# Three more slots for the weight ring of a hybrid encoder block, on eight cores

### What is the reference?

```python
def trunk(x, mem, params):
    for l in range(DEPTH):          # DEPTH = 1, D_MODEL = 1024, 512 tokens per request, float32
        x = x + mixer_block(x, ...)
        x = x + cross_attention(x, mem, ...)
        x = x + swiglu_ffn(x, ...)
    return rms_norm(x, norm_final)

def mixer_block(x, ...):
    proj = rms_norm(x, norm_mix) @ w_in       # -> q, k, v, z, xbc, dt_raw, gate_raw
    y_attn = windowed_gqa(q, k, v, attn_sink) @ w_br_attn
    y_ssm = ssd_branch(xbc, z, dt_raw, ...) @ w_br_ssm      # conv, two scans, gated RMSNorm
    gates = sigmoid(gate_raw)
    merged = gates[..., :D_MODEL] * y_attn + gates[..., D_MODEL:] * y_ssm
    return merged @ w_out

def cross_attention(x, mem, ...):             # 256 memory tokens, 4 heads
    q = rms_norm(x, norm_cross) @ w_q
    k, v = split(rms_norm(mem, norm_mem) @ w_kv)
    return softmax(q @ k.T / 16) @ v @ w_o

def swiglu_ffn(x, ...):                       # FFN_HIDDEN = 2816
    gu = rms_norm(x, norm_ffn) @ w_gate_up
    return (silu(gu[..., :FFN_HIDDEN]) * gu[..., FFN_HIDDEN:]) @ w_down
```

### Which lines change?

The places of three buffers that are dead after the scan stage become ring slots: the SSM gain row joins at the unit `mem` (after the last use of that row), the turned y at `mk 3` (after the last branch product), the gates at `wq 2` (after the merged rows are turned). The four slots of the tokens join at the unit `gu 1 0` and still wait for the cross-attention. A slot that joins is put at the head of the line, so the order in which slots are taken changes. So from the memory stage the ring has six slots, then seven, eight, and in the FFN twelve in place of nine. The loads of two gain rows move behind later units: the FFN row from ahead of `wc 0` to ahead of `wc 2`, the final row from ahead of `gu 2 0` to ahead of `gu 6 0`.

```diff
-GROWS = U["gu", 0, 0] + 1
-SLOT, BEFORE = [], []
+JOINS = {U["mem",]: ("gain", [NR_RAW]), U["mk", 3]: ("turned_y", [NR_RAW + 1]),
+         U["wq", 2]: ("gates", [NR_RAW + 2]), U["gu", 1, 0]: ("tokens", list(range(NR_RAW + 3, NR_RAW + 3 + NR_MORE)))}
+SLOT, BEFORE, JOINED = [], [], {}
+_queue, _last = list(range(NR_RAW)), {}
 for _u in range(NU):
-    if _u < GROWS:
-        SLOT.append(_u % NR_RAW)
-        BEFORE.append(_u - NR_RAW if _u >= NR_RAW else None)
-    elif _u < GROWS + NR_MORE:
-        SLOT.append(NR_RAW + _u - GROWS)
-        BEFORE.append(None)
-    else:
-        BEFORE.append(_u - NR_RAW - NR_MORE)
-        SLOT.append(SLOT[BEFORE[-1]])
+    if _u in JOINS:
+        JOINED[_u] = JOINS[_u][0]
+        _queue = JOINS[_u][1] + _queue
+    _s = _queue.pop(0)
+    SLOT.append(_s)
+    BEFORE.append(_last.get(_s))
+    _last[_s] = _u
+    _queue.append(_s)
...
-    m.gain_ssm = sb("gain_ssm", [P, 2 * D])
+    late = Region(nc, ctx, "late", 3 * UW)
+    m.gain_ssm, m.gates = late.take(2 * D), late.take(2 * D)
+    m.yt_hi, m.yt_lo = late.take(2, XT, P, split=True), late.take(2, XT, P, split=True)
+    late.again()
+    gain_slot, gate_slot, turned_slot = [late.take(UW) for _ in range(3)]
+    m.raw += [gain_slot, turned_slot, gate_slot]
...
     def unit(u):
         if BEFORE[u] is not None:
             sp.wait_ge(sem["w_used"], BEFORE[u] + 1)
-        elif u == GROWS:
-
+        if JOINED.get(u) == "gain":
+            sp.wait_ge(sem["y_gained"], GROUPS)
+        elif JOINED.get(u) == "turned_y":
+            sp.wait_ge(sem["w_used"], U["wb", GROUPS - 1, 1] + 1)
+        elif JOINED.get(u) == "gates":
+            sp.wait_ge(sem["turn_done"], TURN["merged", 1] + 1)
+        elif JOINED.get(u) == "tokens":
             sp.wait_ge(sem["co_done"], 2)
...
-        U["wc", 0]: [lambda: load_gain("g_ffn", 2)], U["gu", 2, 0]: [lambda: load_gain("g_final", 4)],
+        U["wc", 2]: [lambda: load_gain("g_ffn", 2)], U["gu", 6, 0]: [lambda: load_gain("g_final", 4)],
```

More of the change, by code:

```diff
@@ L220, in open_core @@
     m.ss = sb("ss", [P, 3, 16])
-    m.gain_ssm = sb("gain_ssm", [P, 2 * D])
+    late = Region(nc, ctx, "late", 3 * UW)
[4 more added lines that the diff above has]
+    m.raw += [gain_slot, turned_slot, gate_slot]
+    late.again()
+    gain_slot, gate_slot, turned_slot = [late.take(UW, split=True) for _ in range(3)]
+    m.w_lo += [gain_slot, turned_slot, gate_slot]
     m.q_t = sb("q_t", [P, KT, P], F32R)
-    m.gates = sb("gates", [P, 2 * D])
     m.rstd = m.gates[:, 0:SEQ]
@@ L228, in open_core @@
     m.y, m.zs = sb("y", [P, 2, GW]), sb("zs", [P, GW])
-    m.yt_hi, m.yt_lo = sb("yt_hi", [P, 2, XT, P], F32R), sb("yt_lo", [P, 2, XT, P], F32R)
     r = Region(nc, ctx, "tokens", 2 * KT * SEQ)
@@ L1912, in build @@
         sem = {n: nc.alloc_semaphore(name=n) for n in SEM_NAMES}
-        landed = [nc.alloc_semaphore(name=f"w_landed{r}") for r in range(NR_RAW + NR_MORE)]
+        landed = [nc.alloc_semaphore(name=f"w_landed{r}") for r in range(NR_RAW + 3 + NR_MORE)]
         x_landed = [nc.alloc_semaphore(name=f"x_landed{s}") for s in range(SLOTS)]
```

### Where does the old version spend its time?

How to read it: one execution, slowest core, us unless ns; L and a number is a source line. 1 busy time by engine, 2 the same in 40 slices (tenths; PEclk the granted TensorE clock), 3 DMA queues, 4 the chain that set the end, 5 groups by cost and what they waited for, 6 DMA issues and landing times.

```text
span 601.9 us, 6792 instructions; the slowest of 8 cores (587.6 to 601.9 us)
## 1 busy us (share of the span) xinstructions
PE 527.4 (88%) x2611; PEld 422.9 (70%) x2611; DVE 447.3 (74%) x453; ACT 351.7 (58%) x408; POOL 126.2 (21%) x152
## 2 busy tenths in 40 slices
PE   1998889977898799867799899989988989999995
PEld 1676677765677676755687688978877967677774
DVE  3779986896779858987767897427783487778885
ACT  4668384544555264645636876445676467676764
POOL 0634034652565336714200000000000000000000
PEclk9999999978999799997899999999998989999998
DMA  8926736059213923093529952227768359999980
GB/s 233 339 94 195 225 139 143 1 81 335 83 61 45 276 100 139 15 247 157 210 90 299 356 221 84 71 106 281 266 235 301 127 211 315 329 340 343 348 328 36
DMA packets 18384, 117.43 MB, mean 195 GB/s; under 512 B 2160, under 2 KB 2480, under 8 KB 5552
## 3 DMA queue, kind: packets, MB, share of 16 engines
q1 hardware_dynamic: 18352, 117.00, 59.3%
HBM read 116.43 MB, written 0.56 MB: 194 GB/s over the span
## 4 chain that ended last, share of the span: by engine, by line
PE 33%; DVE 25%; DMA 25%; ACT 8%; issue 4%; POOL 3%; SPq 1%; DVEq 0%; ACTq 0%; POOLq 0%
DMA tokens<-w_all_dram 10%; DMA ring<-w_all_dram 10%; PE ps L367 10%; PE ps L370 9%; PE ps L371 9%; DVE work L1555 8%; DVE ring L348 7%; ACT work L941 3%; ACT w_hi L329 3%; POOL work L1342 2%; PE ps L784 2%; DVE work L1573 2%; DMA work<-x_t_dram 2%; DMA work<-sums_dram 1%; DMA ring<-mem_dram 1%
## 5 line engine op out<-in xcount | busy, mean ns | idle before, releaser
L348 DVE TENSOR_TENSOR ring<-ring,w_hi 128x2048 fp32r<-128x2048 f32 x83 | 192.3, 2325 | 59.1 <-ACT w_hi L329 58.8
L329 ACT ACTIVATE w_hi<-ring 128x2048 fp32r<-128x2048 f32 x83 | 158.7, 1915 | 72.3 <-DMA ring<-w_all_dram 55.1
L367 PE MATMUL ps<-tokens,w_hi 128*128 128x512 f32 (+2 forms) x272 | 105.2, 387 | 16.2 <-DVE tokens L1453 14.6
L1555 DVE SCALAR_TENSOR_TENSOR work<-work,taps,work 128x512 f32<-128x512 f32 (+1 forms) x96 | 84.8, 883 | 27.8 <-ACT work L941 24.8
L370 PE MATMUL ps<-tokens,w_hi 128*128 128x512 f32 (+2 forms) x272 | 99.1, 364 | 0.0
L371 PE MATMUL ps<-tokens,ring 128*128 128x512 f32 (+2 forms) x272 | 98.8, 363 | 0.0
L367 PE MATMUL ps<-w_hi,work 128*128 128x512 f32 x164 | 68.0, 415 | 7.2 <-DVE work L1448 2.8
L367 PEld LDWEIGHTS ps<-tokens,w_hi 128*128 128x128 f32 x272 | 54.1, 199 | 28.8 <-issue 18.7
L367 PE MATMUL ps<-w_hi,tokens 128*128 128x256 f32 (+1 forms) x168 | 59.8, 356 | 12.5 <-DVE ring L348 12.4
L371 PE MATMUL ps<-w_hi,work 128*128 128x512 f32 x164 | 65.3, 398 | 0.0
L941 ACT ACTIVATE work<-ps 128x512 f32<-128x512 f32 (+5 forms) x92 | 48.2, 548 | 23.3 <-PE ps L371 12.7
(11 more groups left out here) (196 smaller groups left out, 824.3 us busy)
## 6 DMA issues: line engine op xcount, KB each, us to landing
ring<-w_all_dram SPq DMA_DIRECT2D x83, 1024.0 KB, 8.8
tokens<-w_all_dram SPq DMA_DIRECT2D x16, 1024.0 KB, 20.4
work<-sums_dram SPq DMA_DIRECT2D x8, 512.0 KB, 7.8
work<-x_t_dram SPq DMA_DIRECT2D x4, 512.0 KB, 10.9
gain_ssm<-g_ssm_dram SPq DMA_DIRECT2D x1, 1024.0 KB, 10.3
ring<-mem_dram SPq DMA_DIRECT2D x1, 1024.0 KB, 8.4
work<-reach_dram SPq DMA_DIRECT2D x1, 576.0 KB, 21.8
work<-g_mem_dram SPq DMA_DIRECT2D x1, 512.0 KB, 8.3
```

The costliest lines, as they stand in the source:

```text
L329: act.activation(m.w_hi[:, u % NR_HI], m.raw[SLOT[u]], ACT.Copy).then_inc(sem["w_hi_ready"], 1)
L348: eng.tensor_tensor(m.w_lo[SLOT[u]][:, c], m.raw[SLOT[u]][:, c], m.w_hi[:, u % NR_HI, c].bitcast(F32), ALU.subtract).then_inc(sem["w_lo_po ...
L367: mm = pe.matmul(out, l_hi, r_hi, start=start, stop=False)
L1555: dve.scalar_tensor_tensor(dst, src, m.taps[:, c:c + 1], dst, ALU.mult, ALU.add).then_inc(sem["conv_step"], 1)
```

### How fast was the old version?

| | |
|---|---|
| median of 3 runs | 605.42 us (603.84 to 606.76) |
| the profiled execution's own time | 603.7 us |
| span of its slowest core (core 2) | 601.9 us |
| spans of the eight cores | 587.6 to 601.9 us |
| mean granted TensorE clock of the cores | 0.966 to 0.983 |
| PE busy | 527.4 us (88%) |
| DVE busy | 447.3 us (74%) |
| ACT busy | 351.7 us (58%) |
| DMA | 117.43 MB, mean 195 GB/s |
| chain of waits, by engine | PE 33%, DVE 25%, DMA 25%, ACT 8% |

### Did it help?

New time over old: 0.9899, so faster.

| | before | after |
|---|---|---|
| median of 15 runs each, side by side | 606.5 us (603.09 to 613.05) | 601.14 us (595.75 to 610.87) |
| ratio after to before | | 0.9899, 95% interval 0.9870 to 0.9927 |
| the profiled execution's own time | 603.7 us | 600.7 us |
| FFN stage, median of the eight cores (range) | 101.6 us (100.1 to 104.7) | 95.9 us (95.7 to 97.1) |
| memory rows to FFN, mean of the eight cores (range) | 152.2 us (150.7 to 154.4) | 152.1 us (150.6 to 154.7) |

A forecast was written before the change was run, and what follows sets the result against it. TensorE was taken to set the pace, held up repeatedly by late weights. Terms of 2, 3, 4 and 4 us sum to 13 us, taking 605.4 to 592 us, range 585 to 599, faster with 0.91.

The forecast's parts named there:

- the late transfers of 8.41, 6.70 and 11.49 us: From the memory stage on: TensorE sets the pace but waits for weights whose transfers are issued only once a slot is freed.
- The memory rows, 2 us: Memory stage: the rows wait only for the queue, no longer for a freed slot; 2 us of the 8.41 us saved.
- The output and query products, 3 us: Output and query products: seventh and eighth slot hide the 6.70 us transfer, about half of it exposed; 3 us saved.
- The cross-attention, 4 us: Cross-attention: ScalarE's 4.43 us wait for a unit, with the scores behind it, ends with eight slots; 4 us saved.
- The FFN, 4 us: FFN: gain row out of the queue, some three more units in hand; only missing matmuls come back, 4 us.
- The low clock around the start of the FFN stays: Stretch from 480 to 500 us: the granted clock of 0.91 probably stays.
- The way to the other side: Last stage DMA-bound whatever its lead, and memory rows delayed as much as earlier terms give: 606 us; slower given 0.03.

### Why was the prediction wrong?

The measured outcome: the kernel took 0.9899 of its time before, some 6 us less of 606.5. The main cause is the one line of the diff that isn't about slots: the load of the final gain row no longer stands in front of the FFN's weights. With only that load moved (from ahead of the FFN's third step to ahead of its seventh) and the ring as it was, the kernel took 0.9944 (0.9919 to 0.9969) of its time, 3.4 us less, and the FFN stage went from 101.6 us to 97.5 and 97.8 us in two profiles. With the three slots added and both gain rows left where they were, the kernel took 1.0013 (0.9962 to 1.0065), which leaves room for a gain of 2 us, and the FFN stage 100.2 us. With both, the FFN stage takes 95.9 us.

The mechanism. SyncE issues in order. Before the change it reached the load of the final gain row at about 474 us and stood there until 486 us (medians of the cores), when the last normalization had read the row's place; the unit behind it had a free slot all the time. After such a pause the FFN's weights come with the DMA engines fully busy, at 341 to 354 GB/s in the slowest core's rows from 520 to 580 us; at 345 GB/s a unit of 1.049 MB takes 3.04 us, and in the traces the units from the first down unit to the last landed 3.08 us apart in the median. TensorE, when nothing holds it up, needs 95.9 / 33 = 2.91 us for a unit of this stage. A stream slower than its reader never makes a pause good: the FFN took 101.6 / 33 = 3.08 us for each unit, the rate of the transfers. On core 5, which ran this stage at full granted clock in both kernels, ScalarE rounded the first down unit 0.02 us after it had landed before the change, and 12.7 us after it had landed after the change. That lead was used up over the stage, down to 1.9 us at the last unit, and so it just lasted. The Trainium skill (DMA: Bandwidth & Descriptors, Specifications) puts the HBM limit of one core at about 358 GB/s, half of its stack's 716 GB/s; in this case's 20 us rows of the FFN (two cores before, two after) with a DMA share of 0.99 or more the rate was 299 to 367 GB/s, so all but one lie under that figure.

The prediction's steps, one by one:

- *TensorE is held up again and again from the memory stage on, and the late transfers of 8.41, 6.70 and 11.49 us in the chain of waits price it; ending them gives 2, 3 and 4 us.* This is the step that failed, 9 us of the 13 predicted. Between the memory rows and the FFN core 5 took 151.5 us before and 150.7 us after, though ScalarE's 13.3 us of waits for weight units had all gone. Leaving out the cores that ran 10 us of this stretch at half the granted clock, the mean of the cores went from 151.9 to 150.6 us: 1.3 us. What the traces suggest as the reason: ScalarE may round only three units ahead. With five slots a transfer lands at about the time when one of the three rounding buffers comes free; once it lands earlier, ScalarE waits for TensorE to free that buffer. On core 5 its wait for TensorE at the rounding rose from 10.1 to 14.5 us. A wait of an engine that runs ahead of the bottleneck is slack, and the chain shows only what ended last.
- *The memory rows, 2 us.* Nothing. They were issued earlier: counted from ScalarE's start on a certain gate unit, 2.0 us in place of 4.3 us (medians of the cores). But the DMA engines were full there (share 0.96 to 1.02 while the rows were under way), so the transfer took 10.5 us in place of 8.1 and landed 12.6 us after that start in both kernels.
- *The output and query products, 3 us, half of the 6.70 us transfer.* Nothing on the slowest core, from whose chain it was read. From TensorE's last matmul with the output weights to its last with the query weights it took 19.9 us there before and after. Two other cores took 21.6 and 21.9 us before and 19.9 us after, so the term was worth 1.6 to 2.0 us on two cores of eight; part of it is clock, which fell to half there for some 3.4 us.
- *The cross-attention, 4 us.* Nearly right for the slowest core, from which it was read, and wrong as a term. From TensorE's last matmul with the query weights to its last with the memory's value weights it took 19.7 us on that core, 17.2 us on core 5 and 16.3 us on the six others; after the change it took 16.3 us on all eight. So 3.4 us was to be had on one core (with some 3.4 us at half the granted clock among it, right behind TensorE's idle time), 0.9 us on another and nothing on the rest. ScalarE's own wait at that unit had been 4.43 us on the slowest core and 1.4 us in the median of the eight, and where it was 3.3 us, TensorE's idle time was 1.35 us. Here is that place on core 5, which had the 3.3 us, before and after:

```profile
458.82 1.92 ACT L329 ACTIVATE w_hi<-ring 128x2048 fp32r<-128x2048 f32 x1 [3.30 <-DMA ring<-w_all_dram]
...
461.85 2.40 PE L873 MATMUL ps<-tokens,work 128*128 128x256 f32 x10 [1.35 <-ACT work L941]
```
```profile
453.09 3.69 PE L885 MATMUL ps<-tokens,work 128*128 128x256 f32 x16 [0.39 <-ACT work L953]
```

  The slowest core of one execution had been taken for the kernel.
- *The FFN, 4 us, since the gain row no longer stands in the queue and three more units are in hand.* Right in its mechanism and too small: 5.7 us. It was the largest term, not a quarter of the sum. It was too small because 85 matmuls in 20 us were taken for nearly TensorE's own pace; once the weights were there, it did 90 and 91. Of the 5.7 us the row alone gives about 4. The rest, some 1.6 to 1.9 us, needs the slots, and needs them early: with all three joining only at the FFN the stage took 97.2 us, hardly better than with the row alone, and with the slots in place from the memory stage on 95.9 us. The ring then holds the first two FFN units before the cross-attention ends. When TensorE began the FFN, 5 or 6 of its units had landed in place of 4, so one or two more and not three.
- *The low clock around the start of the FFN stays.* It did on the slowest core of each profile: 0.91 in the stretch from 480 to 500 us.
- *The way to the other side: a last stage bound by the DMA engines whatever its lead, and memory rows delayed by the transfers ahead of them.* The memory rows landed no later. The FFN was bound by the DMA engines before, but the lead made up for it: after the change ScalarE never waited for a transfer from the third FFN step on on four of the eight cores, and on the others it waited 4.3 to 8.1 us in all, where it had been 20.8 to 26.9 us.

The strategy that the Trainium skill gives (Perfetto Trace Analysis, Optimization Strategies) is to work on the engines that block the critical path while TensorE idles. This case bears it out from the other side: on core 5, 13.3 us of ScalarE's waits removed where TensorE was hardly held up gave 0.8 us, and 24 us of the same kind of wait removed where the stream was the limit gave 5.7 us.

What stays open: the part of the three slots in the whole time. It is the difference of two ratios, 0.9944 (0.9919 to 0.9969) without them and 0.9899 (0.9870 to 0.9927) with them, from separate occasions whose intervals overlap a little. With the FFN row at its old place and the final row moved, one occasion gave 0.9944 without the slots and 0.9886 (0.9831 to 0.9942) with them. In the FFN stage of the traces the slots' part is 1.6 to 1.9 us. They can also have shortened the time of an execution in which a core with late weights in the middle stages was the slowest one, as core 2 was in the profile before, with 154.2 us in them where 150.6 to 150.7 us is the length without such waits; how often that happens, no run tells. That the three rounding buffers are what holds the middle stages on most cores, and not TensorE's own chain of matmuls, wasn't tried.

### What carries over to other kernels?

Before pricing a wait of a helper engine, look at what it would wait for next: if another limit (here a buffer that TensorE frees) ends at nearly the same time, removing the wait gives little. Read a term from all cores, or from the median one, not from the slowest core of one execution. And where one queue issues everything in order, look for small loads with a late condition in front of a saturated stream: moving one 0.5 MB row gave 3.4 us, and 3 MB of additional buffers without it gave nothing that could be measured.

### What did the runs show of the hardware?

- An earlier issue into full DMA engines brought nothing. The 1 MB of memory rows was issued 2.3 us earlier while the engines' share was 0.96 to 1.02, took 10.5 us from issue to landing where it had taken 8.1 us, and landed at the same time.
- A core can lose some 3.6 us in the memory stage to a low granted clock. After the change core 2 shows 0.76 in that stretch (10 us of it at half the clock) while core 1 shows 1.00, and its rounding of the fourth memory key unit came 20.0 us after that of the first, against 16.4 us on core 1. The kernel before has the same on core 3, with 0.75:

```profile
328.40:345.00 16.60, 14.90 (x65) 12.21 (x64) 13.85 (x19) 12.12 (x15) 0.00 (x0) 0.76 1.00 341
```
```profile
335.90:350.00 14.10, 11.81 (x67) 9.46 (x66) 12.09 (x18) 11.14 (x14) 0.00 (x0) 1.00 1.01 347
```
```profile
329.80:350.00 20.20, 18.08 (x81) 15.06 (x79) 15.82 (x23) 14.53 (x20) 0.00 (x0) 0.75 0.77 258
```

  These 3.6 us are as large as the effects under study and fall on different cores from run to run; a stage is best compared on cores with the same clock.
